# A mixture-of-experts loop: the second pair's down products in one run, the combining behind them, and the next gathering split around both

## The chip, the cores and the metric

The kernel runs on one core of a Trainium2 chip. The metric is the time of one execution in microseconds on the device; the median of three runs of the kernel before is 1727.9 us (1727.74 to 1729.15). One further execution was taken with the hardware profiler, and all durations below come from it.

## The reference

Two layers, 256 tokens of width 1024, float32. Each layer is a mixer (differential attention with an RWKV scan in the first layer, a gated delta rule in the second), a layer norm, a mixture of experts and a second layer norm. The change lies in the mixture of experts alone:

```python
def swiglu(h, wg, wu, wd):
    return (jax.nn.silu(h @ wg) * (h @ wu)) @ wd
...
def moe_ffn(x, router_w, router_b, exp_gate, exp_up, exp_down, sh_gate, sh_up, sh_down):
    ...
    def expert_block(args):
        tok, e = args
        return swiglu(h_pad[tok], exp_gate[e], exp_up[e], exp_down[e])
    ...
    routed = jnp.zeros((t + 1, d), F32).at[slot_tok].add(yb.astype(F32) * slot_gate[:, None])[:t]
    shared = swiglu(h, sh_gate, sh_up, sh_down)
    return (routed.astype(x.dtype) + shared).reshape(bn, s, d)
```

There are 64 experts with a hidden width of 256; each token goes to 8 of them. An expert's gate, up and down weights are 1 MB each.

## The kernel before, in words

**Work of the loop.** `expert_loop` (TensorE's part at L1913) takes the 64 experts of a layer four at a time: 16 iterations, of which 15 run in a hardware loop with `more=True` and the last stands alone with `more=False`. The four experts of an iteration are two *pairs*, `p` = 0 and 1. Each expert has 64 slots for tokens, so the two experts of a pair fill 128 rows: one in PSUM partitions 0 to 63, the other in 64 to 127. The steps of an iteration on TensorE are these.

- `gather` (matmul at L1923): a one-hot matrix picks the tokens of the four experts. For each of 8 slices `kt` of the width, 4 matmuls of 256 columns with a stationary operand of 128 columns; slice `kt` is written to PSUM bank `4 + kt // 2`. It is done one iteration ahead. ScalarE copies banks 4 and 5 out (L2129), VectorE banks 6 and 7 (L2251).
- `turn_gates` (L1935): four transposes of the gates, also for the next iteration, just before the loop's end.
- `gate_up` (L1952): a pair's gate and up products, PSUM bank `4 + p`. The stationary operand has 64 columns, and the two experts of the pair take the two halves of the array.
- `turn_pair` (L1964): two transposes of a pair's activations, which VectorE copies out (`turned_out`, L2263) and announces with `turned_ready`.
- `down` (L1972): half `h` of the output of a pair, into PSUM bank `6 + h`, again with stationary operands of 64 columns in two halves of the array: 4 matmuls, each of which is two records in the trace. ScalarE rounds the result out of PSUM (L2140, `y_lo`), and VectorE takes the rest (`y_out`, L2268, `y_hi`). So one bank serves half `h` of both pairs in turn.
- `combine` (L1996): 4 matmuls of 512 columns with a stationary operand of 128 columns add half `h` of a pair to the sum of all experts, which stays in PSUM banks 0 to 3. It waits for `y_lo` and `y_hi`.

**Order.** Each engine has its own program, written out by hand; no scheduler moves anything. TensorE's order is that of the calls in `experts` (L2005). ScalarE's and VectorE's programs aren't touched.

**Weights.** SyncE issues all weight loads on one queue into two rings of four buffers: `wide` (gate and up, L1796 to L1798) and `narrow` (down, L1802). Within an iteration it issues the four experts' wide loads and then the four narrow ones. Before each it waits until TensorE has added to `wide_used` or `narrow_used` often enough; TensorE adds to `narrow_used` four times in an iteration, in `down` and in `combine`.

Of the kernel before, what the change touches and what calls it, by code (L numbers as in the profile page):

```python
# [33 lines left out]
KT = D // P  # L34
# [86 lines left out]
def build_program(nc, a, out, stages=("M0", "E0", "M1", "E1")):  # L121
    with ExitStack() as ctx:
# [211 lines left out]
        def gu_view(slot, kt):  # L334
            return wide[:, slot, :].rearrange("p (g k f) -> p k g f", g=2, k=KT)[:, kt, :, :]
# [1560 lines left out]
        def _(pe):  # L1896
# [16 lines left out]
            def expert_loop(o, iters, base, wide0, narrow0):  # L1913

                q = S

                def gather(kts):

                    for kt in kts:
                        c = (kt % 2) * EPI * SLOTS  # L1920
                        for tt in range(TT):
                            for part in range(2):
                                last = mm(ps[:, 4 + kt // 2, c:c + EPI * SLOTS], h_parts[:, tt, part, kt, :],  # L1923
                                          oh[:, tt].rearrange("p e s -> p (e s)"),
                                          start=(tt == 0 and part == 0), stop=(tt == 1 and part == 1))
                        if kt % 2:
                            last.then_inc(q[o + "gathered"], 1)

                def turn_gates(it, ahead):

                    pe.wait_ge(q[o + "gated_ready"], it + (base + ahead + 1))
                    pe.wait_ge(q[o + "gathered_lo"], it * 2 + (2 * base + 2 * ahead + 2))
                    for g in range(2):
                        for tt in range(TT):
                            t = nc.tensor.transpose(ps[:, 5, g * SEQ + tt * P:g * SEQ + (tt + 1) * P],  # L1935
                                                    ohg[:, tt, 2 * g:2 * g + 2, :].rearrange("p e s -> p (e s)"), ident)
                    t.then_inc(q[o + "gates_turned"], 1)

                def load_wait(it, p):

                    for e in range(2):
                        n = wide0 + 2 * p + e
                        pe.wait_ge(q[f"{o}wide_loaded{n % RING}"], it * 48 + 48 * (n // RING + 1))

                def gate_up(it, p, kts):

                    for kt in kts:
                        if p == 0 and kt % 2 == 0:

                            pe.wait_ge(q[o + ("gathered_lo" if kt < 4 else "gathered_hi")], it * 2 + (2 * base + kt % 4 // 2 + 1))  # L1950
                        for e in range(2):
                            last = mm(ps[64 * e:64 * e + 64, 4 + p, :], hTe[:, p, kt, 64 * e:64 * e + 64],  # L1952
                                      gu_view((wide0 + 2 * p + e) % RING, kt), start=(kt == 0), stop=(kt == KT - 1))
                            if kt == KT - 1:
                                last.then_inc(q[o + ("wide_used" if e == 0 else "gate_up_done")], 1)
                            if (p, kt, e) == (1, 0, 0):

                                last.then_inc(q[o + "wide_used"], 1)

                def turn_pair(it, p):  # L1960

                    pe.wait_ge(q[o + "act_ready"], it * 2 + (2 * base + p + 1))
                    for j in range(2):
                        t = nc.tensor.transpose(ps[:, 4 + p, j * P:(1 + j) * P], act_tok[:, p, j::2], ident)  # L1964
                    t.then_inc(q[o + "pair_turned"], 1)

                def down(p, h):

                    for j in range(2):
                        for e in range(2):  # L1970
                            slot = (narrow0 + 2 * p + e) % RING
                            last = mm(ps[64 * e:64 * e + 64, 6 + h, :],  # L1972
                                      turned[:, p, j * P + 64 * e:j * P + 64 * e + 64],
                                      narrow[:, slot, j * D + h * 512:j * D + h * 512 + 512],
                                      start=(j == 0), stop=(j == 1))
                            if (p, h, j, e) == (0, 0, 0, 0):

                                last.then_inc(q[o + "wide_used"], 1)
                            if j == 1 and e == 0 and h == 1:
                                last.then_inc(q[o + "narrow_used"], 1)  # L1980
                    last.then_inc(q[o + "down_done"], 1)

                def down_wait(it, p):

                    pe.wait_ge(q[o + "turned_ready"], it * 2 + (2 * base + p + 1))
                    for e in range(2):
                        n = narrow0 + 2 * p + e
                        pe.wait_ge(q[f"{o}narrow_loaded{n % RING}"], it * 16 + 16 * (n // RING + 1))

                def combine(it, p, h):  # L1990

                    pe.wait_ge(q[o + "y_lo"], it * 4 + (4 * base + 2 * p + h + 1))
                    pe.wait_ge(q[o + "y_hi"], it * 4 + (4 * base + 2 * p + h + 1))
                    for part in range(2):
                        for tt in range(TT):
                            last = mm(ps[:, 2 * tt + h, :], ohT[:, p, tt * P:(tt + 1) * P],  # L1996
                                      y_parts[:, p, part, h * 512:(h + 1) * 512],
                                      start=False, stop=False, skip_group_check=True)
                            if (h, part, tt) == (0, 0, 0):

                                last.then_inc(q[o + "narrow_used"], 1)
                    if h == 1:
                        last.then_inc(q[o + "pair_combined"], 1)

                def experts(it, more):  # L2005

                    load_wait(it, 0)
                    gate_up(it, 0, range(KT))
                    load_wait(it, 1)

                    pe.wait_ge(q[o + "gates_out"], it * 2 + (2 * base + 2))
                    gate_up(it, 1, range(0, 6))
                    turn_pair(it, 0)
                    gate_up(it, 1, range(6, KT))
                    down_wait(it, 0)
                    down(0, 0)
                    down(0, 1)
                    turn_pair(it, 1)
                    combine(it, 0, 0)
                    down_wait(it, 1)  # L2020
                    down(1, 0)
                    combine(it, 0, 1)
                    down(1, 1)
                    if more:

                        pe.wait_ge(q[o + "onehot_ready"], it + (base + 2))
                        gather(range(0, 4))
                    combine(it, 1, 0)
                    if more:
                        gather(range(4, 6))  # L2030
                    combine(it, 1, 1)
                    if more:
                        gather(range(6, KT))
                        turn_gates(it, 1)

                pe.wait_ge(q[o + "onehot_ready"], base + 1)
                gather(range(KT))
                turn_gates(0, 0)
                with pe.Fori(0, iters - 1) as it:
                    experts(it, True)  # L2040
                experts(iters - 1, False)


            pe.sem_inc(S["wide_used"], RING)
            pe.sem_inc(S["narrow_used"], RING)
            for i, st in enumerate(stages):
# [45 lines left out]
                with pe.If(many > SLOTS):  # L2092
                    o = "over_"
# [316 lines left out]
```

## Time and profile before

| | |
|---|---|
| median of three runs | 1727.9 us |
| the profiled execution, its own time | 1728.33 us |
| its span, first to last instruction | 1726.5 us |
| TensorE busy | 1578.5 us, 91% of the span |
| VectorE, ScalarE, GpSimd busy | 718.4, 411.0, 111.5 us |
| mean granted TensorE clock over the span | 0.950 |
| granted clock and DMA rate in one iteration (692.02 to 722.44 us) | 1.00; 413 GB/s |
| whole span: bytes moved, mean rate | 470.89 MB, 273 GB/s |

The two expert loops stand near 297 to 780 us and 1227 to 1711 us of the span. A row of the timeline gives a start, a length, the engine, the line, output and inputs, sizes and a count, and in brackets the idle time before and what ended it; several instructions of a kind in a row are one row. The end of a matmul is modelled, so what a group of matmuls costs is read from its start to the start of the next group. PEld is TensorE's loading of stationary operands.

### The profile page before, as it was taken

The page shows a single profiled execution, that of the slowest core. Times are in us where ns is not written, and L with a number is a line of the kernel's source. Part 1 is how long each engine was busy: PE and PEld are TensorE (multiplying, and loading weights), DVE is VectorE, ACT ScalarE, POOL GpSimd, SP SyncE. Part 2 cuts the span into 40 slices and gives each one's busy share as a digit, 9 for nine tenths or more (in the row PEclk, how much of TensorE's full clock was granted, in tenths as well). Part 3 has the DMA queues.
Part 4 walks back from the last instruction along what each step waited for, and adds up shares of the span by engine and source line. Part 5 has one row for each costly group of instructions (what it writes and reads, how often), then busy time and mean ns, then how long its engine had stood idle before and what let it go on. Part 6 is the DMA issues. An engine that isn't in the chain of part 4 may idle for free.

```text
span 1726.5 us, 30037 instructions
## 1 busy us (share of the span) xinstructions
PE 1578.5 (91%) x12396; PEld 999.2 (58%) x12396; DVE 718.4 (42%) x1107; ACT 411.0 (24%) x626; POOL 111.5 (6%) x93
## 2 busy tenths in 40 slices
PE   5888959999999999996988999596999999999996
PEld 5876827454444545446988999475454544445452
DVE  2694545222222322227877454735432222223224
ACT  3353220111111111114555422731011111111111
POOL 1003400000000000002000160220000000000000
PEclk8998968999999999997989999797999999999998
DMA  9310064999999999993432002208599999999993
GB/s 319 123 50 2 4 234 187 376 417 410 410 416 412 414 415 411 416 404 125 145 122 74 2 4 96 103 15 333 215 416 409 410 415 412 417 412 414 414 412 128
DMA packets 102643, 470.89 MB, mean 273 GB/s; under 512 B 10080, under 2 KB 11248, under 8 KB 69280
## 3 DMA queue, kind: packets, MB, share of 16 engines
q1 hardware_dynamic: 100480, 463.21, 67.2%
q0 software_dynamic: 2080, 6.45, 1.2%
q8 instruction: 67, 1.10, 0.3%
q14 instruction: 16, 0.13, 0.0%
HBM read 468.58 MB, written 1.05 MB: 272 GB/s over the span
## 4 chain that ended last, share of the span: by engine, by line
PE 84%; DVE 8%; ACT 4%; DMA 2%; issue 1%; SPq 0%; POOL 0%; DVEq 0%; ACTq 0%
PE ps L1952 26%; PE ps L1972 13%; PE ps L328 9%; PE ps L1923 7%; PE ps L1996 7%; PE ps L494 5%; PE ps L1397 3%; PE ps L692 2%; PE ps L2066 2%; PE ps L1964 2%; PE ps L669 1%; DMA wide_ring<-in_l_w_in 1%; DMA arena<-in_l_router_b 1%; PE ps L2058 1%; PE ps L1935 1%
## 5 line engine op out<-in xcount | busy, mean ns | idle before, releaser
L1952 PE MATMUL ps<-wide_ring,arena 128*64 128x512 f32 x2048 | 453.6, 595 | 0.0
L1952 PEld LDWEIGHTS ps<-wide_ring,arena 128*64 128x64 f32 x2048 | 141.4, 137 | 265.1 <-issue 261.2
L1972 PE MATMUL ps<-narrow_ring,arena 128*64 128x512 f32 x1024 | 239.3, 598 | 0.0
L328 PE MATMUL ps<-xT_high,w_parts 128*128 128x256 f32 x1120 | 215.0, 292 | 15.9 <-ACT w_parts L304 11.1
L328 PEld LDWEIGHTS ps<-xT_high,w_parts 128*128 128x128 f32 x1120 | 181.9, 197 | 18.6 <-issue 12.2
L2268 DVE TENSOR_TENSOR y_parts<-ps,y_parts 128x512 fp32r<-128x512 f32 x128 | 88.2, 689 | 196.5 <-ACT y_parts L2140 196.5
L2136 ACT ACTIVATE arena<-ps 128x256 f32<-128x256 f32 x64 | 24.6, 384 | 563.4 <-PE ps L1952 563.4
L1923 PEld LDWEIGHTS ps<-one_hots,h_parts 128*128 128x128 f32 x1024 | 132.0, 189 | 34.0 <-issue 24.3
L1996 PE MATMUL ps<-y_parts,one_hots_turned 128*128 128x512 f32 x512 | 146.0, 406 | 0.8 <-DVE y_parts L2268 0.8
L1972 PEld LDWEIGHTS ps<-narrow_ring,arena 128*64 128x64 f32 x1024 | 67.8, 136 | 132.9 <-issue 132.2
L1923 PE MATMUL ps<-one_hots,h_parts 128*128 128x256 f32 x1024 | 140.0, 285 | 2.9 <-DVE one_hots L2236 2.9
L2140 ACT CAST y_parts<-ps 128x512 fp32r<-128x512 f32 x128 | 75.0, 586 | 240.5 <-PE ps L1972 240.5
L2257 DVE SCALAR_TENSOR_TENSOR arena<-arena,ps 128x256 f32<-128x256 f32 x64 | 30.8, 482 | 202.7 <-ACT arena L2136 202.7
L1996 PEld LDWEIGHTS ps<-y_parts,one_hots_turned 128*128 128x128 f32 x512 | 87.2, 189 | 40.6 <-issue 27.6
L309 DVE TENSOR_TENSOR w_parts<-wide_ring,w_parts 128x2048 fp32r<-128x2048 f32 x37 | 84.5, 2287 | 44.6 <-ACT w_parts L304 44.5
L2263 DVE COPY arena<-ps 128x256 f32<-128x256 f32 x64 | 27.2, 425 | 175.3 <-PE ps L1964 175.3
L328 PE MATMUL ps<-xT_low,w_parts 128*128 128x256 f32 x384 | 96.9, 289 | 0.0
L2251 DVE COPY arena<-ps 128x512 f32<-128x512 f32 x64 | 44.3, 692 | 120.2 <-PE ps L1923 120.2
L304 ACT CAST w_parts<-wide_ring 128x2048 fp32r<-128x2048 f32 x37 | 70.2, 1904 | 43.2 <-PE ps L328 34.7
L328 PEld LDWEIGHTS ps<-xT_low,w_parts 128*128 128x128 f32 x384 | 76.2, 198 | 0.4 <-issue 0.2
L494 PE MATMUL ps<-wide_ring 64*64 64x64 f32 x1792 | 52.6, 218 | 0.0
L494 PEld LDWEIGHTS ps<-wide_ring 64*64 64x64 f32 x1792 | 52.5, 135 | 0.2 <-POOL wide_ring L513 0.2
(356 smaller groups left out, 1665.2 us busy)
## 6 DMA issues: line engine op xcount, KB each, us to landing
wide_ring<-in_l_exp_gate SPq DMA_DIRECT2D x128, 1024.0 KB, 9.5
wide_ring<-in_l_exp_up SPq DMA_DIRECT2D x256, 512.0 KB, 11.0
narrow_ring<-in_l_exp_down SPq DMA_DIRECT2D x128, 1024.0 KB, 15.9
wide_ring<-in_l_w_in SPq DMA_DIRECT2D x37, 512.0 KB, 5.5
wide_ring<-in_l_w_in SPq DMA_DIRECT2D x18, 1024.0 KB, 8.6
wide_ring<-in_l_w_out SPq DMA_DIRECT2D x12, 512.0 KB, 4.9
wide_ring<-in_l_w_out SPq DMA_DIRECT2D x6, 1024.0 KB, 7.9
ln_gain<-in_l_ln_g POOLq DMA_DIRECT2D x4, 512.0 KB, 6.7
```

The lines of the kernel that those rows point to most:

```text
L304: nc.scalar.copy(parts(u % 2, 0, u, st), w).then_inc(S["w_high"], 1)
L309: ns.tensor_tensor(parts(u % 2, 1, u, st), w, parts(u % 2, 0, u, st).bitcast(F32), ALU.subtract).then_inc(S[f"w_low{u % 2}"], 1)
L328: last = nc.tensor.matmul(ps[:, u % 4, half * 256:(half + 1) * 256], lhsT, rhs, start=(n == 0), stop=(n == 3 * KT - 1))
L494: last = nc.tensor.matmul(ps[half(par), bank, u * CS:(u + 1) * CS], left[half(par), n * b + u, :], cst[half(par), C_IDC:C_IDC + CS] if rig ...
L1397: last = mm(ps[:, 2 * tt + h, :], y, parts(u % 2, 0 if n < 8 else 1, u, "M1")[:, k], start=(j == 0 and n == 0), stop=(j == 3 and n == 11))
L1923: last = mm(ps[:, 4 + kt // 2, c:c + EPI * SLOTS], h_parts[:, tt, part, kt, :], oh[:, tt].rearrange("p e s -> p (e s)"), start=(tt == 0 an ...
L1952: last = mm(ps[64 * e:64 * e + 64, 4 + p, :], hTe[:, p, kt, 64 * e:64 * e + 64], gu_view((wide0 + 2 * p + e) % RING, kt), start=(kt == 0), ...
L1972: last = mm(ps[64 * e:64 * e + 64, 6 + h, :], turned[:, p, j * P + 64 * e:j * P + 64 * e + 64], narrow[:, slot, j * D + h * 512:j * D + h ...
L1996: last = mm(ps[:, 2 * tt + h, :], ohT[:, p, tt * P:(tt + 1) * P], y_parts[:, p, part, h * 512:(h + 1) * 512], start=False, stop=False, ski ...
L2140: nc.scalar.copy(y_parts[:, p, 0, h * 512:(h + 1) * 512], ps[:, 6 + h, :]).then_inc(S[o + "y_lo"], 1)
L2251: v.tensor_copy(hTe[:, :, 2 * b:2 * b + 2, :].rearrange("p q k s -> p k q s"), ps[:, 4 + b, :].rearrange("p (k q s) -> p k q s", k=2, q=2) ...
L2268: v.tensor_tensor(y_parts[:, p, 1, h * 512:(h + 1) * 512], ps[:, 6 + h, :], y_parts[:, p, 0, h * 512:(h + 1) * 512].bitcast(F32), ALU.subt ...
```

## The change

In `experts` the two downs of pair 1 now stand side by side. Ahead of them stands the gathering of slices 0 and 1 for the next iteration, where `combine(it, 0, 0)` stood. Behind them come the two combines of pair 0, the gathering of slices 2 and 3, the two combines of pair 1, and the gathering of slices 4 to 7. The downs of pair 1 get a wait for `y_hi`, since they write the banks that VectorE reads for pair 0; before, a combine with that wait stood ahead of each. Two of the four additions to `narrow_used` move: one from `combine(it, 0, 0)` to the first matmul of `down(1, 0)`, and one from `combine(it, 1, 0)` to `combine(it, 0, 0)`.

```diff
@@ -1976,7 +1976,8 @@
                             if (p, h, j, e) == (0, 0, 0, 0):
 
                                 last.then_inc(q[o + "wide_used"], 1)
-                            if j == 1 and e == 0 and h == 1:
+                            if (j, e, h) == (1, 0, 1) or (p, h, j, e) == (1, 0, 0, 0):
+
                                 last.then_inc(q[o + "narrow_used"], 1)
                     last.then_inc(q[o + "down_done"], 1)
 
@@ -1996,7 +1997,7 @@
                             last = mm(ps[:, 2 * tt + h, :], ohT[:, p, tt * P:(tt + 1) * P],
                                       y_parts[:, p, part, h * 512:(h + 1) * 512],
                                       start=False, stop=False, skip_group_check=True)
-                            if (h, part, tt) == (0, 0, 0):
+                            if (p, h, part, tt) == (0, 0, 0, 0):
 
                                 last.then_inc(q[o + "narrow_used"], 1)
                     if h == 1:
@@ -2016,21 +2017,23 @@
                     down(0, 0)
                     down(0, 1)
                     turn_pair(it, 1)
+                    if more:
+
+                        pe.wait_ge(q[o + "onehot_ready"], it + (base + 2))
+                        gather(range(0, 2))
+                    down_wait(it, 1)
+                    for h in range(2):
+
+                        pe.wait_ge(q[o + "y_hi"], it * 4 + (4 * base + h + 1))
+                        down(1, h)
                     combine(it, 0, 0)
-                    down_wait(it, 1)
-                    down(1, 0)
                     combine(it, 0, 1)
-                    down(1, 1)
                     if more:
-
-                        pe.wait_ge(q[o + "onehot_ready"], it + (base + 2))
-                        gather(range(0, 4))
+                        gather(range(2, 4))
                     combine(it, 1, 0)
-                    if more:
-                        gather(range(4, 6))
                     combine(it, 1, 1)
                     if more:
-                        gather(range(6, KT))
+                        gather(range(4, KT))
                         turn_gates(it, 1)
 
                 pe.wait_ge(q[o + "onehot_ready"], base + 1)
```

TensorE in the loop before, from the transposes of pair 1 (L1964) to the first combine of pair 1; `narrow_ring` marks downs (64 columns stationary), `y_parts` combines and `one_hots` gathers (128 columns stationary); REGISTER_ALU and ISA rows work out what a wait compares with:

```order
L1964 MATMUL ps<-constants_sb,arena 128x128 x2
L1992 ISA
L1996 MATMUL ps<-y_parts,one_hots_turned 128x512 x4
L1988 REGISTER_ALU
L1972 MATMUL ps<-narrow_ring,arena 64x512 x4
L1992 REGISTER_ALU
L1996 MATMUL ps<-y_parts,one_hots_turned 128x512 x4
L1972 MATMUL ps<-narrow_ring,arena 64x512 x4
L2026 REGISTER_ALU
L1923 MATMUL ps<-one_hots,h_parts 128x256 x16
L1992 REGISTER_ALU
L1996 MATMUL ps<-y_parts,one_hots_turned 128x512 x4
```

Each of the two groups of downs has combines ahead of it and combines or gathers behind it. The same stretch of TensorE's program with the change (the combine's line is now L1997):

```order
L1964 MATMUL ps<-constants_sb,arena 128x128 x2
L2022 REGISTER_ALU
L1923 MATMUL ps<-one_hots,h_parts 128x256 x8
L1989 REGISTER_ALU
L2027 ISA
L1972 MATMUL ps<-narrow_ring,arena 64x512 x4
L2027 REGISTER_ALU
L1972 MATMUL ps<-narrow_ring,arena 64x512 x4
L1997 MATMUL ps<-y_parts,one_hots_turned 128x512 x8
L1923 MATMUL ps<-one_hots,h_parts 128x256 x8
L1993 REGISTER_ALU
L1997 MATMUL ps<-y_parts,one_hots_turned 128x512 x4
```

Two runs of downs with combines on both sides became one run of downs, with a gather ahead of it and combines behind it. In the last iteration, without gathers, TensorE's downs of pair 1 now stand directly behind the transposes:

```order
L1964 MATMUL ps<-constants_sb,arena 128x128 x2
L1952 MATMUL ps<-wide_ring,arena 64x512 x4
L1972 MATMUL ps<-narrow_ring,arena 64x512 x8
L1964 MATMUL ps<-constants_sb,arena 128x128 x2
L1972 MATMUL ps<-narrow_ring,arena 64x512 x8
L1997 MATMUL ps<-y_parts,one_hots_turned 128x512 x16
```

There, before, one combine stood between the transposes and the first down, one between the downs, and two at the end. On SyncE, ScalarE and VectorE no instruction moves.

## Rows read from the trace of the kernel before

**Rows 1.** The page, part 4: the chain that ended last, by line.

```profile
PE ps L1952 26%; PE ps L1972 13%; PE ps L328 9%; PE ps L1923 7%; PE ps L1996 7%; PE ps L494 5%; PE ps L1397 3%; PE ps L692 2%; PE ps L2066 2%; PE ps L1964 2%; PE ps L669 1%; DMA wide_ring<-in_l_w_in 1%; DMA arena<-in_l_router_b 1%; PE ps L2058 1%; PE ps L1935 1%
```

**Rows 2.** Timeline of TensorE, the gates' transposes that end an iteration, both layers.

```profile
326.38 0.60 PE L1935 MATMUL ps<-constants_sb,arena 128*128 128x128 f32 x4
...
1227.07 0.60 PE L1935 MATMUL ps<-constants_sb,arena 128*128 128x128 f32 x4
...
1592.11 0.60 PE L1935 MATMUL ps<-constants_sb,arena 128*128 128x128 f32 x4
```

**Rows 3.** Stretches of one iteration: engines' busy time, clock, DMA share, GB/s.

```profile
326.98:357.40 30.42, 30.42 (x155) 14.21 (x156) 8.51 (x15) 4.29 (x8) 0.00 (x0) 1.00 1.02 418
...
387.82:418.24 30.42, 30.42 (x155) 14.21 (x156) 8.45 (x15) 4.29 (x8) 0.00 (x0) 1.00 1.01 407
```

**Rows 4.** Timeline of TensorE from pair 0's downs to the next iteration.

```profile
706.32 3.60 PE L1972 MATMUL ps<-narrow_ring,arena 128*64 128x512 f32 x16
709.86 0.50 PE L1964 MATMUL ps<-constants_sb,arena 128*128 128x128 f32 x2
710.11 1.17 PE L1996 MATMUL ps<-y_parts,one_hots_turned 128*128 128x512 f32 x4
711.21 1.94 PE L1972 MATMUL ps<-narrow_ring,arena 128*64 128x512 f32 x8
713.08 1.20 PE L1996 MATMUL ps<-y_parts,one_hots_turned 128*128 128x512 f32 x4
714.21 1.94 PE L1972 MATMUL ps<-narrow_ring,arena 128*64 128x512 f32 x8
716.08 2.18 PE L1923 MATMUL ps<-one_hots,h_parts 128*128 128x256 f32 x16
718.09 1.09 PE L1996 MATMUL ps<-y_parts,one_hots_turned 128*128 128x512 f32 x4
719.02 1.11 PE L1923 MATMUL ps<-one_hots,h_parts 128*128 128x256 f32 x8
...
721.84 0.60 PE L1935 MATMUL ps<-constants_sb,arena 128*128 128x128 f32 x4
722.37 0.65 PE L1952 MATMUL ps<-wide_ring,arena 128*64 128x512 f32 x2
```

**Rows 5.** Timeline of TensorE's weight loads around pair 1's first downs.

```profile
711.70 0.14 PEld L1972 LDWEIGHTS ps<-narrow_ring,arena 128*64 128x64 f32 x2 [0.28 <-issue]
712.12 0.14 PEld L1972 LDWEIGHTS ps<-narrow_ring,arena 128*64 128x64 f32 x2 [0.28 <-issue]
713.08 0.77 PEld L1996 LDWEIGHTS ps<-y_parts,one_hots_turned 128*128 128x128 f32 x4 [0.81 <-issue]
```

**Rows 6.** Timeline of VectorE in the same place.

```profile
708.87 0.69 DVE L2268 TENSOR_TENSOR y_parts<-ps,y_parts 128x512 fp32r<-128x512 f32 x1 [1.41 <-ACT y_parts L2140]
710.39 0.43 DVE L2263 COPY arena<-ps 128x256 f32<-128x256 f32 x1 [0.83 <-PE ps L1964]
```

**Rows 7.** Timeline of TensorE and VectorE in the first layer's last iteration.

```profile
771.23 0.42 DVE L2263 COPY arena<-ps 128x256 f32<-128x256 f32 x1 [0.83 <-PE ps L1964]
...
777.68 0.69 DVE L2268 TENSOR_TENSOR y_parts<-ps,y_parts 128x512 fp32r<-128x512 f32 x1 [2.33 <-ACT y_parts L2140]
...
778.52 1.17 PE L1996 MATMUL ps<-y_parts,one_hots_turned 128*128 128x512 f32 x4 [0.41 <-DVE y_parts L2268]
```

**Rows 8.** Timeline of SyncE's issues and ScalarE's work at gate_up's end, one iteration.

```profile
699.11 0.38 ACT L2136 ACTIVATE arena<-ps 128x256 f32<-128x256 f32 x1 [10.65 <-PE ps L1952]
...
709.33 0.39 SPq L1798 DMA_DIRECT2D wide_ring<-in_l_exp_up  x1
...
718.52 0.33 SPq L1802 DMA_DIRECT2D narrow_ring<-in_l_exp_down  x1
```

**Rows 9.** DMA issues at 709.3 to 709.4 us: count, KB each, us to landing.

```profile
wide_ring<-in_l_exp_up SPq DMA_DIRECT2D x1, 512.0 KB, 14.8
```

**Rows 10.** A stretch of 1.9 us while SyncE issues narrow loads, columns as in rows 3.

```profile
709.47:711.37 1.90, 1.90 (x12) 1.07 (x10) 1.07 (x3) 0.58 (x1) 0.00 (x0) 1.00 0.94 321
```

More of the change, by code:

```diff
@@ L2018, in experts @@
                     turn_pair(it, 1)
-                    combine(it, 0, 0)
-                    down_wait(it, 1)
-                    down(1, 0)
-                    combine(it, 0, 1)
-                    down(1, 1)
                     if more:
                         pe.wait_ge(q[o + "onehot_ready"], it + (base + 2))
-                        gather(range(0, 4))
+                        gather(range(0, 2))
[3 more added lines that the diff above has]
+                        down(1, h)
+                    combine(it, 0, 0)
+                    combine(it, 0, 1)
+                    if more:
+                        gather(range(2, 4))
                     combine(it, 1, 0)
-                    if more:
-                        gather(range(4, 6))
                     combine(it, 1, 1)
                     if more:
-                        gather(range(6, KT))
+                        gather(range(4, KT))
                         turn_gates(it, 1)
```

## The prediction

> **What bounds the kernel now.** I read the page's chain first: the four steps of the expert loop's matmuls hold 53% of the span (26, 13, 7 and 7%) [rows 1], all on TensorE. Next the timeline at the loop's end: in the first layer the closing transposes stand at 326.38 and 721.84 us, 13 iterations apart [rows 2, 4], in the second at 1227.07 and 1592.11, 12 apart [rows 2]. Both give 30.42 us for an iteration, to a hundredth. The stretches of one iteration then show TensorE busy for all 30.42 us at full clock, and beside it a DMA share of 1.0 at 407 to 418 GB/s [rows 3]. Two resources look full, so I had to see which one waits. A wide load issued at 709.33 lands 14.8 us later, at 724.1 [rows 8, 9]. It is the last load of pair 1, whose products begin when pair 0's end: the iteration before began at 722.37 - 30.42 = 691.95, and ScalarE took up pair 0's result at 699.11 [rows 4, 8], 7.2 us in, so here at about 729.5. The load is 5.4 us early. TensorE sets the period, and DMA follows with little to spare. An edit of TensorE's order counts in full, 15 times a layer, as long as DMA can follow.
>
> **What the change removes.** It is a question of how a group of matmuls costs more beside another kind. All costs are from start to start [rows 4].
> - Four combines between gathers cost 719.02 - 718.09 = 0.93 us; the same four between two groups of downs 714.21 - 713.08 = 1.13.
> - Eight gathers cost 0.945: from 719.02 to 721.84 stand two eights and one combine of 0.93, so (2.82 - 0.93) / 2. Sixteen of them behind downs cost 718.09 - 716.08 = 2.01, 0.12 more than twice 0.945. That 0.12 is the price of coming from 64 columns to 128.
> - Eight down records between combines cost 1.87 (both groups). Sixteen in one run, ahead of the transposes, cost 709.86 - 706.32 = 3.54, or 1.77 for eight. The first weight loads after a combine are 711.70 - 711.21 = 0.49 ahead of the next, the later ones 0.42 [rows 4, 5]: entering 64 columns costs some 0.06 in the run itself.
>
> At each such border TensorE pays about 0.1 us on both sides. The rows also say why I think it is the border and not a wait: the weight load of the combine starts only with its matmul, at 713.08, after 0.81 us idle [rows 5], where loads within a run are 0.42 us apart, and VectorE's result for it had long been there.
>
> The Trainium skill, "TensorE: Matmul & The Clock Gate", section "Step-by-step: what each phase is for", says that TensorE pulls a weight load ahead of matmuls in flight when row groups don't conflict or it goes to the background buffer. By that rule the border would be free and the change worth nothing in this term; the trace shows the load not pulled ahead there.
>
> **The sum for one iteration.** Before, from 710.11 to 721.84: 11.73 us. After, in the new order:
> - eight gathers where combine(0, 0) stood: 0.945 and what the place costs, 711.21 - 710.11 = 1.10 against 0.93, so 1.12;
> - sixteen down records: 3.54 + 0.06 = 3.60;
> - two combines behind downs: 2 x 0.93 + 0.12 = 1.98;
> - eight gathers, 0.945; two combines, 1.86; sixteen gathers, 2 x 0.945 = 1.89.
>
> That is 11.40, a gain of 0.33 us: one entry and one exit fewer. Lower bound: only the extra of the sandwiched combine goes, 1.13 - 0.93 = 0.20. Upper bound: of the 0.17 that the place behind the transposes costs, only the exit stays, which is 1.13 - 0.93 - 0.12 = 0.08; the gain is then 0.42. I take 0.33, whose every term is a row of the same kind in the same place.
>
> **New waits, costed at nothing.** The downs of pair 1 wait for turned_ready and y_hi. VectorE's copy of pair 1 ends at 710.39 + 0.43 = 710.82 [rows 6]; from such an end to the matmul it releases took 778.52 - 778.37 = 0.15 in the last iteration [rows 7], so a down could start at 710.97. The eight gathers hold TensorE until 711.23. They cover the wait with 0.26 us to spare; without them it would cost some 0.7. Behind the waiting sequencer stands all of TensorE's program, so any wait here counts in full. y_hi for the first half ended at 708.87 + 0.69 [rows 6], and its second half follows the copy directly, while the first eight downs run. The combines now come later than the results they need, so they wait less. The gathers write banks 4 to 7 in the same order as before, behind the same readers. ScalarE's and VectorE's copies of gathered banks 4 and 5 come no later against the loop's end, and 6 and 7 are spread over 1.89 us, in which two copies fit; the next gate_up needs the last of them only at its sixth slice.
>
> **The last iteration** has no gathers. The copy ends at 771.65 [rows 7], the downs start at 771.80, take 3.60, and sixteen combines 4 x 0.93 + 0.12 = 3.84: 779.24. Before, the last combine waited 0.41 us for VectorE and started at 778.52, to end 0.93 later at 779.45. Gain 0.2 a layer.
>
> **SyncE's queue.** Of the narrow buffers' releases the second comes about 1.1 us later (behind eight gathers instead of at the first combine) and the last some 3 us earlier (ahead of gathers; it was issued at 718.52 [rows 8]). All wide loads of the iteration are already issued by then, so no transfer is put behind another; I cost it at nothing.
>
> **Sum:** 30 x 0.33 + 2 x 0.2 = 10.3 us. The profiled execution took 1728.3 (span 1726.5 and 1.8 around it), so 1718.0; the median of the runs is 0.4 lower, so **1717.6 us**. With the bounds 0.20 and 0.42 the gain is 6.4 to 13.0: 1721.5 to 1714.9.
>
> **The rivals.**
> - *DMA takes over in part.* An iteration loads 12 MB, 12.58 million bytes; at the new period of 30.09 us that is 418 GB/s, the best row and no more [rows 3]. At the present mean (12.58 / 30.42, 413.6 GB/s) DMA would fall behind 0.33 us an iteration, 5.0 us over 15, and the lead is 5.4: no wait. At 411 (30.61 us) it falls behind 7.8, so TensorE waits 2.4 a layer: 1722.4. For it: the share of 1.0, and rows at 407. Against: the 413.6 is what TensorE asked for, not a ceiling. 7%.
> - *Slower, by the narrow loads.* While SyncE issues the first narrow loads, DMA falls to 321 GB/s for 1.9 us [rows 10]. The change moves the last two issues close to them. If that spread and every iteration ran at the worst row's 407 GB/s, it would take 30.91 us: 0.82 behind each time, 12.3 over a layer, less 5.4 of lead, 6.9 twice: 1731.4. It decides from about 408.6 GB/s on, where the wait eats the whole gain. Against it: two iterations with the same issues ran at 418 and 407, so issues alone don't do it. 6%.
> - *The borders' cost comes back, no change.* If the 0.1 us are a wait of the sequencer and not of the array, or the head of the downs waits 0.33 us for turned_ready (the copy would have to end 0.59 later than it does), the time stays at 1727.9. Here belongs also the rule above, by which the border is free. The rows speak against all three. 7%.
> - *The forecast*: 80%.
>
> **How the numbers follow.** A measurement of this kernel tells 0.2%, 3.5 us, from no change. The forecast and most of the first rival lie below 1724.4: faster 86%; the third, and the edge of the first, same 8%; slower 6%. The range takes in the bounds of the border's cost and the first rival: 1715 to 1723, with 13% left out.
>
> **What would show it.** In the changed profile the loop's period should be 30.09 us, sixteen down records of pair 1 in one run of about 3.6 us, the two combines behind them about 1.98, and no idle time at the first down. A period that stays 30.09 early in a layer and grows late would be DMA falling behind, with idle time at the first gate_up of pair 1. A period of 30.4 with a gap ahead of the first down would be turned_ready. If the borders are still 0.1 us but the sum doesn't fall, the forecast's main term is wrong.

## The result and the profile after

The changed kernel takes **1714.28 us** (median of 4 runs, 1713.93 to 1715.89) against 1727.82 us for the kernel before beside it (4 runs, 1725.67 to 1729.15). The ratio is 0.9925, with a 95% interval of 0.9912 to 0.9937. That is faster, as forecast, and by more than forecast: the time lies 0.7 us below the predicted range of 1715.0 to 1723.0.

The profiled execution took 1713.93 us. From its page come the span, the rate of DMA in 40 slices (part 2), the chain of waits by line (part 4), and three groups of matmuls (part 5: count, busy us, mean ns of one, idle us before them and what ended it):

```profile
span 1712.1 us, 30039 instructions
...
GB/s 322 124 50 2 4 237 187 374 417 418 418 418 417 418 418 416 420 406 134 136 133 65 2 4 89 111 7 344 201 418 415 417 418 418 418 417 417 419 416 135
...
PE ps L1952 26%; PE ps L1972 13%; PE ps L328 9%; PE ps L1997 7%; PE ps L1923 7%; PE ps L494 5%; PE ps L1397 3%; PE ps L692 2%; PE ps L2069 2%; PE ps L1964 2%; DVE w_parts L309 1%; PE ps L669 1%; DMA wide_ring<-in_l_w_in 1%; DVE arena L1579 1%; PE ps L1261 1%
...
L1952 PE MATMUL ps<-wide_ring,arena 128*64 128x512 f32 x2048 | 453.6, 595 | 0.0
...
L1972 PE MATMUL ps<-narrow_ring,arena 128*64 128x512 f32 x1024 | 232.2, 595 | 1.0 <-DVE arena L2266 1.0
...
L1997 PE MATMUL ps<-y_parts,one_hots_turned 128*128 128x512 f32 x512 | 132.1, 400 | 0.0
```

The chain is the one of [rows 1]: TensorE still sets the period. In both loops the gate and up products (L1952) never wait for a weight, and the combines never for their input. The downs (L1972) wait 1.0 us in all, and the rows below show that this is in the two last iterations alone. In the loops DMA now runs at 415 to 420 GB/s in every full slice.

The period, from the transposes that end an iteration (timeline of TensorE, as in [rows 2]), and one iteration as a stretch (columns as in [rows 3]):

```profile
684.60 0.60 PE L1935 MATMUL ps<-constants_sb,arena 128*128 128x128 f32 x4
...
714.67 0.60 PE L1935 MATMUL ps<-constants_sb,arena 128*128 128x128 f32 x4
...
1639.27 0.60 PE L1935 MATMUL ps<-constants_sb,arena 128*128 128x128 f32 x4
1669.33 0.60 PE L1935 MATMUL ps<-constants_sb,arena 128*128 128x128 f32 x4
```

```profile
684.60:714.67 30.07, 30.07 (x155) 14.52 (x154) 8.45 (x14) 4.19 (x8) 0.00 (x0) 1.00 1.02 418
```

An iteration takes 30.07 us where it took 30.42, in both layers and to the end of each. This is the stretch of TensorE's timeline that answers to [rows 4], and VectorE's beside it, which answers to [rows 6]:

```profile
703.03 0.50 PE L1964 MATMUL ps<-constants_sb,arena 128*128 128x128 f32 x2
703.29 1.20 PE L1923 MATMUL ps<-one_hots,h_parts 128*128 128x256 f32 x8
704.41 3.65 PE L1972 MATMUL ps<-narrow_ring,arena 128*64 128x512 f32 x16
708.00 2.14 PE L1997 MATMUL ps<-y_parts,one_hots_turned 128*128 128x512 f32 x8
709.98 1.10 PE L1923 MATMUL ps<-one_hots,h_parts 128*128 128x256 f32 x8
710.91 2.00 PE L1997 MATMUL ps<-y_parts,one_hots_turned 128*128 128x512 f32 x8
712.75 2.07 PE L1923 MATMUL ps<-one_hots,h_parts 128*128 128x256 f32 x16
714.67 0.60 PE L1935 MATMUL ps<-constants_sb,arena 128*128 128x128 f32 x4
```

```profile
703.57 0.43 DVE L2266 COPY arena<-ps 128x256 f32<-128x256 f32 x1 [0.83 <-PE ps L1964]
703.91 0.68 DVE L2271 TENSOR_TENSOR y_parts<-ps,y_parts 128x512 fp32r<-128x512 f32 x1
```

Read from start to start, the six terms are 1.12 us (eight gathers; predicted 1.12), 3.59 (sixteen down records; 3.60), 1.98 (two combines; 1.98), 0.93 (0.945), 1.84 (1.86) and 1.92 (1.89). They sum to 714.67 - 703.29 = 11.38 us, predicted 11.40, against 11.73 before: 0.35 less. VectorE's copy ends at 704.00, and the first down starts at 704.41 directly behind the gathers, without idle time.

The last iteration of the first layer, after (TensorE and VectorE):

```profile
763.16 0.50 PE L1964 MATMUL ps<-constants_sb,arena 128*128 128x128 f32 x2
...
763.70 0.42 DVE L2266 COPY arena<-ps 128x256 f32<-128x256 f32 x1 [0.83 <-PE ps L1964]
...
764.18 3.65 PE L1972 MATMUL ps<-narrow_ring,arena 128*64 128x512 f32 x16 [0.52 <-DVE arena L2266]
...
767.77 3.93 PE L1997 MATMUL ps<-y_parts,one_hots_turned 128*128 128x512 f32 x16
...
771.73 1.22 DVE L2219 SCALAR_TENSOR_TENSOR x_tok<-x_tok,ps 128x1024 f32<-128x1024 f32 x1 [2.51 <-PE ps L1997]
```

And the two rows of before that give the same stretch there, from the same transposes to the layer norm's first instruction:

```profile
770.70 0.50 PE L1964 MATMUL ps<-constants_sb,arena 128*128 128x128 f32 x2
...
779.72 1.22 DVE L2216 SCALAR_TENSOR_TENSOR x_tok<-x_tok,ps 128x1024 f32<-128x1024 f32 x1 [1.35 <-PE ps L1996]
```

It took 9.02 us and takes 8.57. From the last closing transposes to the layer norm, the first layer gains 0.46 us (27.46 to 27.00) and the second 0.44 (27.44 to 27.00).

So the loops give 30 x 0.353 + 0.46 + 0.44 = **11.5 us** (the mean period went from 30.420 to 30.067). The two spans differ by 14.4. The other 2.9 lie outside the loops, where the programs don't differ: the first loop's first closing transposes stand at 293.73 us and stood at 295.96, and from the first layer's norm to the second loop it takes 446.60 us and took 447.35. Whether the change reaches there is what the first experiments ask.

### The profile page after: what moved, and what is told of

It is laid out like the page before. It is cut to its first block, busy times and chain, and to the rows that moved or that the text cites. A ratio compares the mean times of both kernels' runs of the same rounds, so it can differ in the third digit from the quotient of the medians.

```text
span 1712.1 us, 30039 instructions
## 1 busy us (share of the span) xinstructions
PE 1561.6 (91%) x12396; PEld 1004.5 (59%) x12396; DVE 718.3 (42%) x1107; ACT 407.9 (24%) x626; POOL 111.5 (7%) x93
## 4 chain that ended last, share of the span: by engine, by line
PE 83%; DVE 9%; ACT 4%; DMA 2%; issue 1%; SPq 0%; POOL 0%; DVEq 0%; ACTq 0%
PE ps L1952 26%; PE ps L1972 13%; PE ps L328 9%; PE ps L1997 7%; PE ps L1923 7%; PE ps L494 5%; PE ps L1397 3%; PE ps L692 2%; PE ps L2069 2%; PE ps L1964 2%; DVE w_parts L309 1%; PE ps L669 1%; DMA wide_ring<-in_l_w_in 1%; DVE arena L1579 1%; PE ps L1261 1%
## 5 line engine op out<-in xcount | busy, mean ns | idle before, releaser
L1952 PE MATMUL ps<-wide_ring,arena 128*64 128x512 f32 x2048 | 453.6, 595 | 0.0
L1952 PEld LDWEIGHTS ps<-wide_ring,arena 128*64 128x64 f32 x2048 | 141.4, 137 | 264.9 <-issue 261.0
L1972 PE MATMUL ps<-narrow_ring,arena 128*64 128x512 f32 x1024 | 232.2, 595 | 1.0 <-DVE arena L2266 1.0
L328 PE MATMUL ps<-xT_high,w_parts 128*128 128x256 f32 x1120 | 212.3, 289 | 16.5 <-ACT w_parts L304 10.6
L328 PEld LDWEIGHTS ps<-xT_high,w_parts 128*128 128x128 f32 x1120 | 179.7, 195 | 19.0 <-issue 11.7
L1972 PEld LDWEIGHTS ps<-narrow_ring,arena 128*64 128x64 f32 x1024 | 70.7, 137 | 133.3 <-issue 127.9
L1997 PE MATMUL ps<-y_parts,one_hots_turned 128*128 128x512 f32 x512 | 132.1, 400 | 0.0
L1997 PEld LDWEIGHTS ps<-y_parts,one_hots_turned 128*128 128x128 f32 x512 | 91.6, 188 | 43.2 <-issue 26.0
L328 PE MATMUL ps<-xT_low,w_parts 128*128 128x256 f32 x384 | 95.6, 286 | 0.0
L328 PEld LDWEIGHTS ps<-xT_low,w_parts 128*128 128x128 f32 x384 | 75.0, 195 | 0.4 <-issue 0.2
L2132 ACT COPY arena<-ps 128x512 f32<-128x512 f32 x64 | 37.8, 590 | 78.9 <-PE ps L1923 78.9
```

The costliest lines, as they stand in the source:

```text
L328: last = nc.tensor.matmul(ps[:, u % 4, half * 256:(half + 1) * 256], lhsT, rhs, start=(n == 0), stop=(n == 3 * KT - 1))
L1972: last = mm(ps[64 * e:64 * e + 64, 6 + h, :], turned[:, p, j * P + 64 * e:j * P + 64 * e + 64], narrow[:, slot, j * D + h * 512:j * D + h ...
```

## The experiments

**Both kernels again**, without an edit, to see what repeats.

> The kernel before, run against itself, as a control. Of the 14.4 us between the two profiled spans, 11.5 lie in the expert loops (30 x 0.353 and 2 x 0.46) and 2.9 outside them, 2.2 of these ahead of the first loop. Theory 'scatter': stages that neither kernel changes differ by 1 to 3 us from execution to execution, so this profile's first loop starts anywhere from about 293 to 297 us, its period is again 30.42 us, and its median is within 0.1% of before. Rival 'the change reaches outside the loop': every execution of this code starts its first loop near 296 us.

> The changed kernel again. Scatter: period 30.07 us again, first loop starts anywhere from 293 to 297 us, and over five rounds the gain comes nearer to the loops' 11.5 us (ratio about 0.9933). Rival 'reaches outside': first loop near 293.7 us again, gain again 13 to 14 us (ratio 0.992).

The kernel before took 1728.14 us (1725.41 to 1729.35, 11 runs), the changed one 1714.66 (1714.04 to 1717.54, 5 runs; ratio 0.9924, 0.991 to 0.9937). The periods repeat to a hundredth: 30.42 and 30.07. But the first loop's first closing transposes again stand 2 us apart (295.86 and 293.94), so a third profile was taken of the kernel before:

> The kernel before once more, one profile. Both of its profiles so far start the first loop at 295.9 us and rise to the full granted clock at 26.7 to 26.8 us; the four profiles of other kernels start it at 293.4 to 293.9 us and rise at 24.2 to 25.0. Theory 'scatter': the time of the rise differs by execution and not by kernel, and the loop's start goes with it; a third profile may fall anywhere between. Rival 'the change reaches outside the loop': 295.9 us again.

It took 1726.78 us. The table has the five profiles and those of the kernels told below, whose stages outside the loops are the same program. Its second column is the time at which TensorE's granted clock rises from 0.50 to 1.00 of full speed (the levels of 1.2 and 2.4 GHz) early in the first layer's mixer; the matmuls of L328 start 0.21 us apart before it and 0.12 after. (In the profiles with a rise at 25.0 to 25.3 us no clock is recorded ahead of it; the matmuls, 0.21 us apart, show the half rate there.)

| profile | clock rises | first loop's first closing transposes | layer norm to second loop's |
|---|---|---|---|
| before | 26.69 | 295.96 | 447.35 |
| before, again | 26.80 | 295.86 | 447.58 |
| before, third | 25.29 | 294.24 | 447.52 |
| changed | 24.71 | 293.73 | 446.60 |
| changed, again | 25.02 | 293.94 | 450.01 |
| two runs | 24.22 | 293.41 | 447.69 |
| no cover | 24.31 | 293.50 | 448.82 |
| late release | 24.16 | 293.17 | 446.46 |
| half combine | 26.61 | 295.76 | 450.10 |
| one run | 25.05 | 294.18 | 447.78 |

Two profiles of before agreed on 295.9, and it looked as if the change moved something ahead of its loop. The third profile says no: 294.24. In all ten, with either order of the loop, the first loop's transposes stand 268.9 to 269.3 us behind the clock's rise. The rise comes up to 2.6 us earlier or later from one execution to the next; in the first pair of profiles it lies 1.98 us apart, which is most of their 2.2 us. The other column goes from 446.5 to 450.1, for the changed kernel alone from 446.60 to 450.01; what moves it was not found. Both are scatter between executions and not the change. All 44 runs of before have a mean of 1727.4 us and a standard deviation of 1.3, the 9 of the changed kernel 1715.0 and 1.2: 12.4 us apart, with a standard error of 0.4. The loops explain 11.5 of it. The other 0.9 is twice the standard error; no row shows it, and it stays open.

**Two runs.** If the borders between 64 and 128 columns are the price, then splitting pair 1's downs by one combine again must bring the old period back, though the gathers stay ahead of them.

```diff
-                    for h in range(2):
-
-                        pe.wait_ge(q[o + "y_hi"], it * 4 + (4 * base + h + 1))
-                        down(1, h)
+                    pe.wait_ge(q[o + "y_hi"], it * 4 + (4 * base + 1))
+                    down(1, 0)
                     combine(it, 0, 0)
+                    pe.wait_ge(q[o + "y_hi"], it * 4 + (4 * base + 2))
+                    down(1, 1)
                     combine(it, 0, 1)
```

(The release of a narrow buffer in the first combine moves to the second.)

> As the changed kernel, with the gathers where it has them, but the downs of pair 1 in two runs again: the first combine of pair 0 stands between them. Theory 'borders': the period goes back by one border pair, to 30.07 + 0.34 = 30.41 us, and nearly all of the gain is lost (about 1724 to 1728 us). Rival 'places': the gain comes from the gathers' new places and from later combines that wait less; the period stays near 30.1 us.

It took 1726.77 us (1725.36 to 1731.87, 10 runs), a ratio of 1.0 (0.9991 to 1.0009), and its period is 30.41 us. Its timeline of TensorE:

```profile
707.47 1.20 PE L1923 MATMUL ps<-one_hots,h_parts 128*128 128x256 f32 x8
708.59 1.94 PE L1972 MATMUL ps<-narrow_ring,arena 128*64 128x512 f32 x8
710.46 1.20 PE L1997 MATMUL ps<-y_parts,one_hots_turned 128*128 128x512 f32 x4
711.59 1.94 PE L1972 MATMUL ps<-narrow_ring,arena 128*64 128x512 f32 x8
713.46 1.19 PE L1997 MATMUL ps<-y_parts,one_hots_turned 128*128 128x512 f32 x4
714.49 1.10 PE L1923 MATMUL ps<-one_hots,h_parts 128*128 128x256 f32 x8
```

The sandwiched combine costs 1.13 us again and each half of the downs 1.87, the numbers of [rows 4]. Everything else is that of the changed kernel. One entry and one exit cost 30.413 - 30.067 = 0.346 us, and they are the whole gain of the period.

The changed kernel's own trace says whether the price lies in the border or in a wait of TensorE's sequencer. These are weight loads from the middle of its sixteen downs, the first behind them, and the semaphore instructions ahead of that combine (line, count, length in ns, start of the first and the last in us):

```profile
705.33 0.14 PEld L1972 LDWEIGHTS ps<-narrow_ring,arena 128*64 128x64 f32 x2 [0.28 <-issue]
705.75 0.14 PEld L1972 LDWEIGHTS ps<-narrow_ring,arena 128*64 128x64 f32 x2 [0.28 <-issue]
706.18 0.14 PEld L1972 LDWEIGHTS ps<-narrow_ring,arena 128*64 128x64 f32 x2 [0.28 <-issue]
...
708.00 1.70 PEld L1997 LDWEIGHTS ps<-y_parts,one_hots_turned 128*128 128x128 f32 x8 [0.81 <-issue]
```

```profile
L1994 PEldq EVENT_SEMAPHORE  x2: 51/51/51, 704.7 to 704.8; - x2
```

Between the two halves of the downs the program has a wait for `y_hi` and no border, and the loads there stay 0.42 to 0.43 us apart. At the border the combine's load comes after 0.81 us idle, though its semaphore instructions were done 3.2 us earlier and VectorE's last result for pair 0 ended at 703.91 + 0.68 = 704.59. So it is the border that costs. Whether that is the number of columns or the division of the array into two halves no run takes apart, since both change together.

**No cover.** The eight gathers that stand between the transposes and the downs go behind the combines of pair 0, so nothing hides the wait for VectorE's copy.

```diff
                     turn_pair(it, 1)
-                    if more:
-
-                        pe.wait_ge(q[o + "onehot_ready"], it + (base + 2))
-                        gather(range(0, 2))
                     down_wait(it, 1)
...
                     if more:
-                        gather(range(2, 4))
+
+                        pe.wait_ge(q[o + "onehot_ready"], it + (base + 2))
+                        gather(range(0, 4))
                     combine(it, 1, 0)
```

> As the changed kernel, but without the gathers of slices 0 and 1 ahead of pair 1's downs; they go behind pair 0's combines with slices 2 and 3. Theory 'borders with a cover': the downs wait for turned_ready as in the last iteration, where TensorE sat idle 0.52 us; the eight gathers cover that, so the period becomes about 30.07 + 0.5 to 0.6 = 30.6 us and the time about 1714.3 + 30 x 0.53 = 1730 us, above the kernel before. Rival 'the border alone': the wait is short, the period stays under 30.2 us.

It took 1740.47 us (1737.71 to 1741.59, 4 runs; ratio 1.007, 1.0055 to 1.0085): slower than either, and by more than expected. The period is 30.82 us in the first layer and 30.93 to 30.97 in the second. The downs of pair 1, one iteration of each layer:

```profile
713.82 3.65 PE L1972 MATMUL ps<-narrow_ring,arena 128*64 128x512 f32 x16 [0.69 <-DVE arena L2264]
...
1591.84 3.65 PE L1972 MATMUL ps<-narrow_ring,arena 128*64 128x512 f32 x16 [0.80 <-DVE arena L2264]
```

VectorE's copies end at 713.59 and 1591.50, so the downs follow 0.23 and 0.34 us behind. In the last iteration of the changed kernel the same wait is 0.52 us, and the downs follow 0.06 behind the copy (764.18 - 764.12). What differs is that in the loop TensorE works out with register instructions what its waits compare with. These are the instructions of `down_wait` (L1989) and of the wait for `y_hi` (L2023) between the copy's end and the first down, in the first and in the second layer:

```profile
L1989 PEldq ALU_OP  x1: 32/32/32, 713.6 to 713.6; - x1
...
L2023 PEldq FUSED_REGOPS  x1: 37/37/37, 713.7 to 713.7; - x1
```

```profile
L1989 PEldq ALU_OP  x1: 32/32/32, 1591.5 to 1591.5; - x1
L1989 PEldq EVENT_SEMAPHORE  x1: 51/51/51, 1591.6 to 1591.6; - x1
...
L2023 PEldq FUSED_REGOPS  x1: 37/37/37, 1591.7 to 1591.7; - x1
```

Two of them run there in every iteration of the first layer, and a semaphore wait more in every one of the second, where the downs come 0.11 us later. In the last iteration none stands there. The counts and the times agree; no run takes the instructions out of the loop. The eight gathers thus hide 0.75 to 0.88 us an iteration, more than twice what the border gives.

**Late release.** The second narrow release of the combines goes back to its old step, the first combine of pair 1.

```diff
-                            if (p, h, part, tt) == (0, 0, 0, 0):
+                            if (p, h, part, tt) == (1, 0, 0, 0):
 
                                 last.then_inc(q[o + "narrow_used"], 1)
```

> As the changed kernel, but the last release of a narrow buffer at the first combine of pair 1 again, so SyncE issues the last narrow load about 3 us later than in the changed kernel, as before. Theory 'borders': TensorE's period stays 30.07 us and DMA stays at about 418 GB/s, the time within 0.1% of the changed kernel's 1714.5 us. Rival 'releases': the earlier issues are why DMA rose from 413 to 418 GB/s; the dips come back, and the loop's period goes towards 30.1 to 30.4 us.

It took 1714.31 us (1713.17 to 1716.55, 4 runs), period 30.07, and DMA at 416 to 419 GB/s in the first layer's loop. When the last narrow buffer is released makes no difference.

**Half combine.** The combine leaves out the remainder part, 2 of its 4 matmuls; this shortens TensorE's iteration by 1.84 us, below what DMA can follow, so it shows DMA's own limit.

```diff
-                    for part in range(2):
+                    for part in range(1):
```

> As the changed kernel, but each combine leaves out the remainder part of the down products (2 of its 4 matmuls), which takes 8 x 0.235 = 1.88 us off an iteration on TensorE; VectorE still works the part out. Theory 'DMA's floor': 12.58 MB at 418 GB/s take 30.10 us, so after the lead of about 5 us is used up (three iterations) the period goes to 30.10 us with waits at gate_up, and the time falls by only about 5 us a layer, to about 1704 to 1706 us. Rival 'TensorE alone': period 28.2 us, 1714.5 - 30 x 1.88 = 1658 us.

It took 1707.42 us (1705.65 to 1711.59, 4 runs), somewhat above what was expected. The period is 28.23 us four times in a layer, then once 29.78 (29.46 in the second layer), and from there on 30.09 to 30.16. A load issued on SyncE, the row of that issue (KB, us to landing), the products that need it, and a stretch of 30 us:

```profile
699.91 1.23 SPq L1798 DMA_DIRECT2D wide_ring<-in_l_exp_up  x1
```

```profile
wide_ring<-in_l_exp_up SPq DMA_DIRECT2D x1, 512.0 KB, 18.9
```

```profile
718.89 1.51 PE L1952 MATMUL ps<-wide_ring,arena 128*64 128x512 f32 x6 [1.69 <-issue]
```

```profile
700.00:730.00 30.00, 28.31 (x145) 13.12 (x144) 8.45 (x14) 4.13 (x8) 0.00 (x0) 1.00 1.02 419
```

The load lands at 699.91 + 18.9 = 718.81, and the products start 0.08 later, after 1.69 us idle. (The profile names "issue", since it shows no one instruction as the releaser; the landing does.) DMA gives 12.58 MB in 30.1 us, 418 GB/s, and no more. In the changed kernel the same load, issued at 702.50, lands after 14.8 us at 717.30, and its pair begins some 7.1 us into the next iteration, about 722.3: the lead is 5 us, and with 30.10 against 30.07 it shrinks by 0.5 in a layer. The Trainium skill, "Perfetto Trace Analysis", section "Roofline", puts a single active core's bound at its 16 DMA engines, about 435 GB/s; the 418 here stay 4% below that.

**One run.** If one border pair fewer is worth 0.35 us, so should the next be. This order has two runs of 64 columns an iteration instead of three: all of gate_up, and then all downs, with both transposes and a gather between them. The first transposes go to PSUM bank 6, and VectorE takes up pair 1's product before it copies pair 0's transposes.

```diff
-                    gate_up(it, 1, range(0, 6))
+                    gate_up(it, 1, range(KT))
                     turn_pair(it, 0)
-                    gate_up(it, 1, range(6, KT))
-                    down_wait(it, 0)
-                    down(0, 0)
-                    down(0, 1)
-                    turn_pair(it, 1)
                     if more:
 
                         pe.wait_ge(q[o + "onehot_ready"], it + (base + 2))
                         gather(range(0, 2))
+                    turn_pair(it, 1)
+                    down_wait(it, 0)
+                    down(0, 0)
+                    down(0, 1)
                     down_wait(it, 1)
...
-                    turned_out(it, 0)
                     times_up(it, 1)
-                    y_out(it, 0, 0)
+                    turned_out(it, 0)
                     turned_out(it, 1)
+                    y_out(it, 0, 0)
```

> Two border pairs instead of three: pair 0 is turned behind both pairs' gate_up, then the gathers of slices 0 and 1, then pair 1 is turned, and the downs of both pairs stand in one run (VectorE works out pair 1's activations before it copies pair 0's transposes; pair 0's transposes go to bank 6). Theory 'borders': TensorE needs 0.34 us less, 29.73 us, as long as DMA's lead of about 5 us lasts; it loses 0.37 an iteration, 5.5 us over a layer, so nearly all of it counts: 1714.5 - 30 x 0.34 + about 1 = 1705 us (between 1704 and 1708). Rival 'a wait takes its place': the downs of pair 1 come 3.5 us behind those of pair 0 and y_hi needs 1.72 + 0.6 + 0.7 and two hand-overs, some 3.3; if it is later, the period stays near 30.07. Rival 'DMA's floor at once': 30.10 us from the first iteration, 1715 us.

It took **1706.79 us** (1706.0 to 1707.37, 4 runs; ratio to before 0.9882, 0.9866 to 0.9898), faster than both kernels. Its timeline of TensorE, and a stretch of one iteration:

```profile
683.69 11.33 PE L1952 MATMUL ps<-wide_ring,arena 128*64 128x512 f32 x52
694.95 0.50 PE L1964 MATMUL ps<-constants_sb,arena 128*128 128x128 f32 x2
695.21 1.21 PE L1923 MATMUL ps<-one_hots,h_parts 128*128 128x256 f32 x8
696.25 0.40 PE L1964 MATMUL ps<-constants_sb,arena 128*128 128x128 f32 x2
696.59 7.09 PE L1972 MATMUL ps<-narrow_ring,arena 128*64 128x512 f32 x32
703.61 2.11 PE L1997 MATMUL ps<-y_parts,one_hots_turned 128*128 128x512 f32 x8
```

```profile
600.00:629.72 29.72, 29.72 (x154) 14.54 (x152) 8.45 (x14) 4.19 (x8) 0.00 (x0) 1.00 1.02 418
```

The period is 29.72 us, 0.347 less than the changed kernel's. It is below DMA's 30.1, and lives on the lead: 15 x 0.38 = 5.7 us against a lead of some 5, and in each layer the last step of the loop takes longer (29.89 and 29.79 us). By these numbers another border saved would meet DMA; no run tried it.

## Why the prediction came out as it did

**What bounds the kernel: right.** TensorE set the period before and sets it after, and DMA followed: its own limit of 30.10 us an iteration now lies 0.03 above the period, and its lead pays for that.

**The border: right in its mechanism, a little small.** Predicted 0.33 us an iteration for one entry and exit fewer; the period fell by 0.353, the split order gave 0.346 back, and the third border was worth 0.347. The six terms were each within 0.03 of their rows, and the sum 0.02 too high; 30 times over that is 0.7 us. The Trainium skill, "TensorE: Matmul & The Clock Gate", section "Step-by-step: what each phase is for", says that a weight load is pulled ahead of matmuls in flight when the row groups don't conflict or it goes to the background buffer. The prediction read a free border out of that; the split order shows that this one costs 0.35 us. Another page of the Trainium skill, "TensorEngine Tiling (Array Packing)", section "Key Properties", says that a change of the tiling mode drains TensorE. The three measurements agree with a price at such a change, 0.35 us for two of them, and don't show the drain itself.

**The new wait: the cost of nothing was right, the margin was not.** The prediction took 0.15 us from the end of a copy to the matmul, measured in a last iteration, and had 0.26 us spare. Without the gathers the downs follow 0.23 and 0.34 us behind the copy in the loop, so with the copy's end at 704.00 and the downs at 704.41 some 0.07 to 0.18 were spare. It was enough.

**The last iteration: mis-sized.** Predicted 0.2 us a layer, measured 0.46 and 0.44. The old order's side was too short: the prediction let the last combine end 0.93 us behind its start, the spacing inside a run. Its own row gives 1.17 [rows 7], and the layer norm began 779.72 - 778.52 = 1.20 behind its start. The new order's side came out near, 8.57 from the transposes to the end where 8.54 was predicted, but by luck: the downs started 0.06 us behind the copy where 0.15 was taken, and the sixteen combines took 771.73 - 767.77 = 3.96 to the layer norm where 3.84 was taken.

**SyncE's queue: right.** The late release changed nothing; the other moved release was not tried by itself.

**The sum and the range: the step that failed.** 10.3 us was predicted and the loops gave 11.5: 0.7 more from the border, 0.5 more from the last iterations, which gained more than twice what they were given. That alone would have been 1716.4, well inside; and with the last iterations at their measured size the range's own bounds would have reached down to 1714.4, where 1714.28 was measured. The rest is a term that the prediction put at nothing without a reason: what the untouched stages scatter. The range's lower end was made from the upper bound of the border's cost (a gain of 13.0, 1714.9) and nothing else, as if the rest of the kernel took the same time in every execution, though the prediction itself says that a measurement tells 3.5 us from no change. The runs scatter with a standard deviation of 1.2 to 1.3 us, so the median of a few lies easily 1 us off: the two medians differ by 13.5 us where the means of all runs differ by 12.4 and the loops by 11.5. Even the mean of the changed kernel's nine runs, 1715.0, stands only at the range's edge; the 0.9 us between 12.4 and 11.5 stays open. An allowance of some 2 us on both sides belonged in the range.

**The rivals.** *DMA takes over in part* did not happen: the 413.6 GB/s before were what TensorE asked for, the 418 after are what DMA can do, and its lead lasts. The half combine shows the rival's mechanism at work, at a period 1.84 us lower. *Slower, by the narrow loads* did not happen: the two issues stand closer together, and DMA runs more evenly than before, with either release. The low stretch of [rows 10] has its like in the split order (369 and 352 GB/s in two stretches of 2 us) and in the one without cover (342), whose periods lie above 30.1. In the changed kernel the stretches of 2 us between 700 and 730 run at 397 to 436 GB/s, where those of before go down to 346. So such a stretch seems to be DMA waiting for buffers that TensorE's longer period frees later, not a limit of DMA; no run tested that by itself. *The borders' cost comes back* is refuted twice, by the order with two runs and by that with one; and that the price is a wait of the sequencer, by the loads shown beside the first of them.

## What to carry to other kernels

Count the changes between narrow and full stationary operands in a TensorE-bound loop, and put matmuls of a kind together; here a pair of changes cost 0.35 us, with combines as with transposes between the narrow products, and the work that fills the gap ahead of the run must be long enough to cover the wait that the new order creates. Price the last group, the one that another engine waits for, by its own row and not by the spacing inside a run. And give a range not only the bounds of the edited terms but also what the untouched stages scatter between executions.

## What the runs showed of the hardware

- One core's weight stream reaches 418 GB/s and holds it for a whole loop, 12.58 MB in 30.1 us; with a period of 30.41 us or more, stretches of 2 us at 342 to 369 GB/s stand between 700 and 730 us in the profiles of three orders (before, two runs, no cover), with 30.07 none below 397 there. Over the first loop, from 340 to 720 us, the lowest such stretch is at 305 GB/s before and at 373 in the changed kernel.
- A wait on TensorE cost more in the hardware loop than outside: the same downs start 0.23 us behind the copy they wait for with two register instructions between, 0.34 with a semaphore wait more, and 0.06 in the last iteration with none.
- The clock's rise early in the first mixer comes at a different time from execution to execution (24.16 to 26.80 us in ten profiles), and the first loop stands 268.9 to 269.3 us behind it in each. So two profiles that agree don't yet show what a kernel does.
